# A hybrid attention and state-space layer on eight cores: feature-major queries and gates, keys beside queries, values beside the first gate

### What is the reference?

```python
u = rms_norm(x, norm_mix)                                  # 512 x 2048
q, k, v, qi, ki, wi, s_in, g_a, g_b = split(u @ w_in)      # 1024,256,256,1024,64,16,512,2048,2048 columns
y_a = sparse_attention(q, k, v, qi, ki, wi, rel_bias)      # top 128 keys by sum_h wi * relu(qi @ ki)
y_b = s5_branch(s_in, ...)                                 # complex diagonal scan over tokens, then GLU
z = sigmoid(g_a) * (y_a @ w_branch_a) + sigmoid(g_b) * (y_b @ w_branch_b)
x = x + z @ w_out
x = x + cross_attention(rms_norm(x), rms_norm(mem), ...)   # 256 memory tokens, 4 heads
x = x + conv_ffn(rms_norm(x), w_up, conv_w, conv_b, w_down)
out = rms_norm(x, norm_final)
```

### What does the change do?

- Query, gate and branch products (`q`, `ga`, `gb`, `wa`, `wb`) become feature-major: the weight columns are the stationary operand (two halves of 64 output rows), the 66 tokens the moving one. Six blocks of features share a bank. The window is multiplied by the norm once instead of each result, and the turning of the queries and of the merged branches goes away.
- The stream begins with `s`; a unit with two key tiles goes before each pair of query units, and one with two value tiles before each pair of first-gate units. The key tiles hold `ki`, `wi` and `k`.
- The state-space chain gets buffers of its own (`spin`, `xs`, two states). VectorE makes the turning factors that GpSimd made; GpSimd makes the low parts of every second `m` unit. The chain's last two quarters and the gelu move into the `m` pass.
- The ring has seven slots instead of eight. The loads of later units are no longer mixed with the last `m` units.

```diff
-RING = 8
+RING = 7
+HALF_P = P // 2
+PER_BANK = 6
+PARTS = [range(j * PER_BANK, min((j + 1) * PER_BANK, KD)) for j in range(3)]
+KEYS = ID + IH + KVH * P
-STREAM = ([("kv", ID + IH + 2 * KVH * P)] * KD + [("s", SPLIT)] * (KD // 2) + [("q", WIDE)] * KD
-          + [("ga", WIDE)] * KD + [("gb", WIDE)] * KD + [("m", SPLIT)] * KD
+STREAM = [("s", SPLIT)] * (KD // 2)
+for _ in range(KD // 2):
+    STREAM += [("keys", 2 * KEYS), ("q", WIDE), ("q", WIDE)]
+for _ in range(KD // 2):
+    STREAM += [("values", 2 * KVH * P), ("ga", WIDE), ("ga", WIDE)]
+STREAM += ([("gb", WIDE)] * KD + [("m", SPLIT)] * KD
...
-_next = END["m"] + AHEAD
-LOADS += list(range(AT["m"] + MEM_RING, AT["m"] + MIXED))
-for _u in range(AT["m"] + MIXED, END["m"]):
-    LOADS += [_u, _next]
-    _next += 1
 LOADS += [u for u in range(RING, len(STREAM)) if u not in LOADS]
...
+            def feature_unit(name, k, rhs, banks, ready=lambda j: None):
+                units = len(UNITS[name])
+                w = need(UNITS[name][k])
+                for j, blocks in enumerate(PARTS):
+                    if k == 0:
+                        ready(j)
+                    for b in blocks:
+                        at = (b - blocks.start) * WIN
+                        for h in range(2):
+                            c = b * P + h * HALF_P
+                            ins = mm(banks[j][h * HALF_P:(h + 1) * HALF_P, at:at + WIN], w[:, c:c + HALF_P], rhs(k),
+                                     k == 0 and b == blocks.start, k == units - 1 and b == blocks.stop - 1)
+                    if k == units - 1 and j < len(PARTS) - 1:
+                        ins.then_inc(sem(f"{name}_set"), 1)
+                ins.then_inc(sem("units_done"), 1)
...
-            run("q", AT["q"], KD, 1, T, window_set, left, ready=q_ready,
-                side={0: [s5_turn(0)], 1: [turn_s, s5_past(0)], 2: [s5_drive(0)], 3: [turn_wi], 12: [s5_out(0)],
-                      13: [s5_turn(1)], 15: [s5_past(1)]})
+            q_jobs = {0: [turn_s, turn_b], 6: [s5_turn(0)], 7: [s5_past(0)], 8: [s5_drive(0)], 9: [s5_turn(1)], 13: [s5_past(1)]}
+            for k in range(KD):
+                if k % 2 == 0:
+                    keys_unit(k // 2)
+                feature_unit("q", k, window_at, q_bank, q_ready)
+                for job in q_jobs.get(k, ()):
+                    job()
...
-            run("ga", AT["ga"], KD, 1, T, window_set, right,
-                side={2: [s5_drive(1)], 6: idx[0:2], 7: idx[2:4], 8: [s5_out(1), s5_turn(2)], 9: [s5_past(2)] + idx[4:6],
-                      10: idx[6:8], 11: idx[8:10], 12: idx[10:12], 13: [s5_drive(2), add_heads]})
+            ga_jobs = {0: [turn_wi, s5_out(0), s5_turn(2)], 1: [s5_drive(1)] + idx[0:2], 2: idx[2:5], 3: idx[5:8], 4: idx[8:11],
+                       5: idx[11:12] + [add_heads], 6: [s5_past(2)], 9: [s5_out(1), s5_turn(3)], 10: [s5_drive(2)],
+                       13: [s5_past(3)]}
+            for k in range(KD):
+                if k % 2 == 0:
+                    values_unit(k // 2)
+                feature_unit("ga", k, window_at, ga_bank, ga_ready)
+                for job in ga_jobs.get(k, ()):
+                    job()
...
-            run("gb", AT["gb"], KD, 1, T, window_set, left,
-                side={1: [s5_out(2), s5_turn(3)], 2: [s5_past(3)], 8: [s5_drive(3)], 9: [spread_mask(0), spread_mask(1)],
-                      10: [spread_mask(2)], 12: [logits(0), logits(1)], 14: [s5_out(3), turn_prob(0), logits(2)],
-                      15: [turn_prob(1)]})
+            gb_jobs = {0: [turn_values], 7: [spread_mask(0), spread_mask(1)], 8: [spread_mask(2)], 10: [logits(0), logits(1)],
+                       13: [turn_prob(0), logits(2)], 14: [turn_prob(1)]}
+            for k in range(KD):
+                feature_unit("gb", k, window_at, gb_bank, gb_ready)
...
             jobs = {0: [weigh(0)], 1: [logits(3)], 3: [turn_prob(2), weigh(1)], 5: [logits(4)], 6: [turn_prob(3)], 7: [weigh(2)],
-                    9: [logits(5)], 10: [turn_prob(4)], 11: [weigh(3)], 13: [turn_prob(5)], 15: [weigh(4)],
-                    18: [weigh(5)], 26: [mem_norms]}
+                    8: [s5_out(2)], 9: [logits(5)], 10: [turn_prob(4), s5_drive(3)], 11: [weigh(3)], 13: [turn_prob(5)],
+                    15: [weigh(4)], 18: [weigh(5)], 22: [s5_out(3)], 26: [mem_norms]}
...
-            run("wa", AT["wa"], HEADS, 1, T, lambda s, k: ya[:, s, k * S:(k + 1) * S], right, ready=wa_ready)
+            for k in range(HEADS):
+                feature_unit("wa", k, lambda i: ya[:, i, :], wa_bank, wa_ready)
...
-            run("wb", AT["wb"], SB, 1, T, lambda s, k: y[:, k, START[s]:START[s] + S], left)
+            for k in range(SB):
+                feature_unit("wb", k, lambda i: y[:, i, :], wb_bank)
...
-            run("wo", AT["wo"], KD, 1, T, lambda s, k: act_z[:, s, k, :], right, ready=turned_rows("z", rows, "merged", 0))
+            pe.wait_ge(sem("merged"), len(PARTS))
+            run("wo", AT["wo"], KD, 1, T, lambda s, k: sig_b[:, k, START[s]:START[s] + S], right)
...
             for u in LOADS:
                 if BEFORE[u] is not None:
                     sp.wait_ge(sem("units_done"), BEFORE[u] + 1)
                 elif SLOT[u] == X_SLOT:
-                    used(sp, "s")
+                    used(sp, "values")
                 elif SLOT[u] == FIRST_S5:
                     sp.wait_ge(sem("gelu_done"), 1)
...
+            mult(window[:, :, :], window[:, :, :], norm[:, FIRST:T].unsqueeze(1).to_broadcast([P, KD, WIN])).then_inc(
+                sem("window_ready"), 1)
...
+            jobs = {0: [(normalise, 0)], 1: [(shift, 3)], 3: [(normalise, 1)], 4: [(state_turn, 2)], 5: [(shift, 4)],
+                    7: [(normalise, 2)], 8: [(keep_y, 2)], 9: [(shift, 5)], 11: [(normalise, 3)], 13: [(mem_squares, 3)],
+                    15: [(mem_low, 3), (normalise, 4)], 16: [(state_turn, 3)], 18: [(normalise, 5)],
+                    22: [(keep_y, 3)], 23: [(gelu, 0)], 24: [(gelu, 1)]}
```

More of the change, by code:

```diff
@@ L112 @@
     _at += _n * P
-END = {n: AT[n] + COUNT[n] for n in AT}
+AT = {n: us[0] for n, us in UNITS.items()}
+END = {n: us[-1] + 1 for n, us in UNITS.items()}
 S5_SLOTS, LATE_SLOTS, MEM_SLOTS = 5, 3, 2
@@ L123 @@
 SLOTS = FIRST_MEM + MEM_SLOTS
-MEM_RING, MIXED = 5, 9
+MEM_RING = 5
 def open_slots(u):
     name = STREAM[u][0]
[L130 to L133, removed]
+    if u < AT["m"]:
+        return range(RING + 1 if u >= END["values"] + RING else RING)
     if name == "m":
@@ L153 @@
 LOADS = list(range(RING, AT["m"])) + sorted(_early, key=lambda u: BEFORE[u])
-_next = END["m"] + AHEAD
-LOADS += list(range(AT["m"] + MEM_RING, AT["m"] + MIXED))
-for _u in range(AT["m"] + MIXED, END["m"]):
-    LOADS += [_u, _next]
-    _next += 1
 LOADS += [u for u in range(RING, len(STREAM)) if u not in LOADS]
-SPLITS = [u for u, (n, _) in enumerate(STREAM) if n in ("kv", "s", "m")]
+SPLITS = [u for u, (n, _) in enumerate(STREAM) if n in ("s", "keys", "values", "m")]
+POOL_LOWS = UNITS["m"][1::2]
+DVE_LOWS = [u for u in SPLITS if u not in POOL_LOWS]
 def layer(nc, wstream, xt, memt, params, xrows, gfinal, b_re, b_im, c_re, c_im, rel, onehot, strips, out):
@@ L230, in layer @@
                  + [x_area[:, i * WIDE:(i + 1) * WIDE] for i in range(MEM_SLOTS)])
-        rest = late[:, more + (LATE_SLOTS - 1) * WIDE:]
+        rest = queries
         oc_rows, oc_t, squares = carve(rest, [SETS * P], [SETS * P], [T])
@@ L288, in layer, with features_of, query_moves, part @@
         rcol = [norm[:, T + j:T + j + 1] for j in range(QT)]
-        rrow = [norm[:, T + QT + s:T + QT + s + 1] for s in range(SETS)]
+        def features_of(banks, j):
+            n = len(PARTS[j])
+            return banks[j][:, 0:n * WIN].rearrange("p (b t) -> p b t", t=WIN)
+        def query_moves(heads, src):
+            own = src[:, :, HALO:WIN].rearrange("p h (s t) -> p h s t", t=S)
+            return ((qt[:, 0:2, heads, :].rearrange("p s h t -> p h s t"), own), (qt[:, 2, heads, :], src[:, :, 0:S]))
+        def part(a, j):
+            return a[:, PARTS[j].start:PARTS[j].stop, :]
+        def memory_keys(h):
+            return mk_bank[h // 2][:, h % 2 * M:(h % 2 + 1) * M]
         fills = {}
@@ L504, in mem_norms, with keys_unit, values_unit @@
                 ended(ins, "mem_norm")
[L507 to L513, removed]
+            def keys_unit(u):
+                w = need_parts(UNITS["keys"][u])
+                for j, at in enumerate(KEYS_AT):
+                    if u == 0 and j == 2:
+                        pe.wait_ge(sem("s_kept"), 1)
+                    for i in range(2):
+                        k, c = 2 * u + i, i * KEYS + at
+                        ins = three(keys_bank[j][:, :], [a[:, c:c + P] for a in w], [a[:, k, :] for a in (x_hi, x_lo)],
+                                    k == 0, k == KD - 1)
+                ins.then_inc(sem("units_done"), 1)
+            def values_unit(u):
+                w = need_parts(UNITS["values"][u])
+                for j in range(KVH):
```

(207 more changed lines are left out.)

528 lines of the change are left out of this document (220 added, 308 removed).

### Where does the old version spend its time?

How to read it: one execution, slowest core, us unless ns; L and a number is a source line. 1 busy time by engine, 2 the same in 40 slices (tenths; PEclk the granted TensorE clock), 3 DMA queues, 4 the chain that set the end, 5 groups by cost and what they waited for, 6 DMA issues and landing times.

```text
span 907.9 us, 15169 instructions; the slowest of 8 cores (901.2 to 907.9 us)
## 1 busy us (share of the span) xinstructions
PE 818.3 (90%) x6688; PEld 356.9 (39%) x6688; DVE 299.6 (33%) x467; ACT 145.0 (16%) x243; POOL 240.7 (27%) x401
## 2 busy tenths in 40 slices
PE   5999999699999999989998799999999999866664
PEld 4787763233333358833225422222222225211111
DVE  5973407528379656321002120123020303200001
ACT  5641123011220154220001110100000000000001
POOL 0788948566757000000000000031130303100000
PEclk9999999788878789999888678899999999999998
DMA  9644779996567647999999767999999999999995
GB/s 268 210 130 155 187 280 289 366 281 249 175 215 262 230 141 233 330 313 331 343 348 335 247 232 282 323 342 345 341 336 338 345 344 329 344 336 344 339 339 187
DMA packets 42841, 257.95 MB, mean 284 GB/s; under 512 B 5048, under 2 KB 5048, under 8 KB 15000
## 3 DMA queue, kind: packets, MB, share of 16 engines
q1 hardware_dynamic: 41040, 252.45, 82.5%
q10 hardware_dynamic: 1736, 4.54, 1.9%
HBM read 255.66 MB, written 1.18 MB: 283 GB/s over the span
## 4 chain that ended last, share of the span: by engine, by line
PE 66%; DMA 18%; DVE 7%; POOL 4%; issue 3%; ACT 1%; ACTq 0%; SPq 0%; DVEq 0%; POOLq 0%
PE bank L347 64%; DMA s_area<-wstream 8%; DMA ring<-wstream 7%; DMA keys_area<-wstream 4%; POOL s_area L1534 2%; PE bank L384 2%; DVE s_area L781 2%; POOL state L1534 1%; DVE s_area L787 1%; DVE s_area L784 1%; DVE acc L1019 0%; DVE ring_parts L816 0%; DVE late L781 0%; ACTq L1287 0%; ACT ring_parts L1265 0%
## 5 line engine op out<-in xcount | busy, mean ns | idle before, releaser
L347 PE MATMUL bank<-ring,window 128*32 128x512 f32 x1104 | 145.5, 676 | 2.6 <-issue 1.7
L1534 POOL TENSOR_TENSOR relu<-late,par 128x1024 f32<-128x1024 f32 (+1 forms) x6 | 16.3, 2715 | 436.9 <-DVE late L791 436.9
L347 PE MATMUL bank<-ring,acc 128*32 128x512 f32 (+1 forms) x1104 | 125.5, 615 | 0.3 <-DVE acc L781 0.3
L1534 POOL TENSOR_TENSOR s_area<-s_area 128x512 f32<-128x512 f32 (+9 forms) x132 | 113.7, 861 | 44.9 <-DVE s_area L984 20.9
L347 PE MATMUL bank<-x_area_parts,ring_parts 128*128 128x256 f32 (+1 forms) x352 | 80.5, 347 | 13.6 <-DVE late_parts L784 11.5
L347 PE MATMUL bank<-s_area,acc 128*32 128x512 f32 (+1 forms) x768 | 84.1, 599 | 0.0
L347 PEld LDWEIGHTS bank<-ring,window 128*32 128x32 f32 x1104 | 38.7, 120 | 95.1 <-issue 94.1
L347 PEld LDWEIGHTS bank<-ring,acc 128*32 128x32 f32 x1104 | 35.8, 114 | 86.3 <-issue 83.9
L347 PE MATMUL bank<-ring_parts,x_area_parts 128*128 128x512 f32 x224 | 65.9, 399 | 1.6 <-DVE s_area L781 1.1
L347 PEld LDWEIGHTS bank<-x_area_parts,ring_parts 128*128 128x128 f32 x352 | 55.9, 195 | 24.9 <-issue 11.2
L787 DVE TENSOR_TENSOR s_rows<-s_rows,bank 128x512 f32<-128x512 f32 x8 | 5.5, 684 | 181.2 <-PE bank L347 181.2
(11 more groups left out here) (246 smaller groups left out, 897.8 us busy)
## 6 DMA issues: line engine op xcount, KB each, us to landing
ring<-wstream SPq DMA_DIRECT2D x118, 1024.0 KB, 16.6
s_area<-wstream SPq DMA_DIRECT2D x46, 1024.0 KB, 21.9
x_area<-wstream SPq DMA_DIRECT2D x26, 1024.0 KB, 16.4
late<-wstream SPq DMA_DIRECT2D x18, 1024.0 KB, 23.0
ring<-wstream SPq DMA_DIRECT2D x24, 512.0 KB, 4.2
keys_area<-wstream SPq DMA_DIRECT2D x9, 1024.0 KB, 23.8
ring<-wstream SPq DMA_DIRECT2D x16, 296.0 KB, 9.3
late<-xt SPq DMA_DIRECT2D x16, 256.0 KB, 11.5
```

The lines of the kernel that those rows point to most:

```text
L347: return nc.tensor.matmul(out_, lhs, rhs, start=start, stop=stop)
L1534: return nc.gpsimd.tensor_tensor(out_, a, b, op)
```

### How fast was the old version?

| what | value |
|---|---|
| time, median of 3 runs | 915.08 us (912.62 to 915.57) |
| the profiled execution | 909.68 us, span of its slowest core 907.9 us |
| spans of the 8 cores | 901.2 to 907.9 us |
| TensorE busy | 818.3 us (90%), 6688 matmuls |
| VectorE, ScalarE, GpSimd busy | 299.6, 145.0, 240.7 us |
| moved by DMA | 257.95 MB, mean 284 GB/s |
| chain that ended last | PE 66%, DMA 18%, DVE 7%, POOL 4% |

### What was expected?

TensorE was taken to bound the kernel until the memory projection ends (near 388 us), the weight stream from 600 us on. The terms summed as 915 - 22 - 8 + 8 = 893 us, 8 in 10 between 866 and 920.

### Faster or slower?

The edit cost 4.0% of the run time.

| | before | after |
|---|---|---|
| time, median | 913.85 us (912.18 to 915.57) | 951.61 us (945.5 to 952.37) |
| ratio, 95% interval | | 1.0398 (1.0349 to 1.0447) |
| span of the slowest core in the profile | 907.9 us | 949.3 us |
| TensorE busy | 818.3 us, 6688 matmuls | 788.7 us, 9052 matmuls |
| VectorE, GpSimd busy | 299.6, 240.7 us | 307.5, 207.0 us |

The account below looks back on a forecast made before the run.

Parts of the forecast that it names:

- The stages behind the memory pass shift with the first part, unit for unit: After the memory projection (near 388 us): whatever the first part saves moves the whole rest forward by the same amount.
- A query or gate unit costs 2.7 us instead of 3.16, 22 us saved: 48 query and gate units: 64 overlapping matmuls of 66 columns replace 24, saving 0.46 us each, 22 us in all.
- What is saved before the memory pass moves everything forward: Up to near 388 us: TensorE bounds, busy 48 to 50 of every 50 us from 200 to 350, so savings carry forward.
- The wait for the last state-space output, 7.9 us, goes because the chain runs beside the memory projection: Last state-space output: its 7.9 us wait for VectorE should go, the chain running later; booked as 8 us saved.
- The ring of seven and two to three units fetched late cost 8 us: Late memory projection, DMA engines idle half the time: seven slots and late-opening state-space area delay two to three units, 8 us.
- The named way to the other side: Query and gate units: weight loads prevent good overlap, 3.6 us each, 21 us lost, about 935 us; 0.23 for slower overall.

### Why the prediction missed

The prediction was 893 us for a kernel that had taken 915 us, and the time became 952 us. The main cause of the slowdown is the order of the work on VectorE: two quarters of the state-space chain and the gelu had been moved into the memory pass (the projection of the memory tokens), in pieces of 13 and 17 us ahead of results that TensorE needs. The pass went from 61 to 90 us on core 7. With the chain's VectorE steps put ahead of the pass and the gelu at its start, and nothing else changed, the pass took 57 us and the kernel 1.0155 (1.0081 to 1.0228) of the time before instead of 1.0398 (1.0349 to 1.0447).

- **The stages behind the memory pass shift with the first part, unit for unit: right, and backward.** From the end of the memory pass to the end it is 517 us before and 521 us after.
- **A query or gate unit costs 2.7 us instead of 3.16, 22 us saved: right in direction, too small.** It costs 2.2 us (64 matmuls, 34.5 ns each, though one lasts 233 ns, so they overlap). This agrees with the Trainium skill, "TensorEngine Tiling (Array Packing)", Tiling Modes, Key Properties, which has the column tiles load and multiply independently of each other. The 3.16 us were a mean over stretches in which the granted clock was 0.8 and 1.00; at 1.00 a unit took 2.6 us before and 2.0 us after. On core 7, TensorE's busy time up to 325 us falls from 301.6 to 255.9 us: 46 us less.
- **What is saved before the memory pass moves everything forward: this step failed first.** The memory pass starts at 329.6 us instead of 330.6 on core 7, and on other cores up to 7 us later. TensorE had been busy all the time only because its work was that long; the 46 us turned into idle time, 69 us of it in the first 325 us where there had been 23. In the second gate (260 to 325 us) the DMA engines are 1.00 busy, where they had been 0.72, so the shorter units come up against the weight stream. Before it the share is 0.44 to 0.57 in three of four windows: the queue that issues the loads waits 181 of the 200 us from 50 to 250 us for TensorE to free a slot, and TensorE waits for others, on the slowest core 14 us for the padded B (a matrix of the state-space chain), behind a load that VectorE waited for; 10 us for a quarter of the chain; 6 us for the queries. With one VectorE instruction moved behind the padded B, the kernel took 1.0264 (1.0207 to 1.0321) instead of 1.0398, 12 us less.
- **The wait for the last state-space output, 7.9 us, goes because the chain runs beside the memory projection: this step has the wrong sign.** The wait did not go. In the pass it became two, of 11.4 and 10.8 us on core 7, where TensorE had waited 2.2 us in all. The rest of the 29 us that the pass grew is 8 us more of busy time: three small matmul jobs of the chain have moved in (5.4 us), and the mean granted clock is 0.85 instead of 0.96 (0.74 on the slowest core). On core 7 it was 0.50, the level of 1.2 GHz, around each of the two waits, and 1.00, the level of 2.4 GHz, between and behind them. The prediction booked the wait as gained and gave no price to what would stand behind the chain in VectorE's in-order queue. VectorE was busy 32 of the 61 us of the pass before and 64 of 90 after, so its busy share alone would not have warned of it.
- **The ring of seven and two to three units fetched late cost 8 us: about the right size, on a wrong reading.** It took the DMA engines to be half idle late in the memory projection. Before the change the share was 0.94 from 350 us to the end of the pass at 391 us, and 0.46 only from 330 to 350 us. Mixing the loads of later units with those of the memory pass again gave a further 0.008 (8 us), from 1.0155 to 1.0072, with overlapping intervals, so that this gain is likely and not shown. For the ring no cost was found: the kernel before with a ring of seven ran at 0.9923 (0.9843 to 1.0003) of its time. In the changed kernel it was not tried.
- **The named way to the other side** (the two halves overlap badly, a unit costs 3.6 us, about 935 us) did not happen. On the slowest core a unit did take 3.6 us at a granted clock of 0.50, shortly after a wait of 10 us, but 2.0 us at 1.00. That this rival's time lay nearer to the measured one is luck; the loss came from waits for VectorE.

With the chain, the loads and the one VectorE instruction all put right, the kernel with the feature-major units takes 0.9884 (0.9840 to 0.9929) of the time before. So the order of VectorE's work and of the loads accounts for the whole loss; the feature-major products do not have to cost anything. Of the 46 us that TensorE saves at most about 11 us reach the end, and how much of these is theirs is open: the smaller ring alone, in the kernel before, measured 0.9923, and the two intervals overlap. That the rest is held back by the second gate, where the DMA engines are full, and by the waits that are left (16 us at the start, 9.5 us for the first quarter of the chain, 8 us for an exponential), was read from the traces and not tried.

The clock's share of the loss was not isolated. The trace shows what a wait does to it: on the slowest core the eight attention matmuls right after the 10 us pause took 2.04 us at a granted clock of 0.50, and eight of the same form at 379.5 us, without a pause before them, 1.23 us at 0.81. The Trainium skill, "TensorE: Matmul & The Clock Gate", Part 1, says that the array's clock is held down unless TensorE has lately been active; the trace agrees with that much, and with the chain's VectorE steps out of the pass the granted clock in it was 1.00.

### What carries over to other kernels?

An engine that is busy all the time is a limit only until its work shrinks: before a saving is booked, look for the stage in which the next limit (here the weight stream) is already full, and for the waits that the long work had hidden. When work is moved into a stage, ask for each in-order queue what stands behind it and who waits for that: 13 us of elementwise steps in one piece cost nothing in a gap of 21 us, and an 11 us wait of TensorE in a stage that lived on short answers from the same engine. An instruction that waits for a load belongs behind everything that does not need the load. And a mean cost per unit that is read from stretches at different clocks is not the cost at full clock.

### What did the runs show of the hardware?

- Float32 matmuls of 66 columns on two groups of 64 output rows run at 34.5 ns each over the stages up to 500 us, although one is recorded with 222 ns (median). The 64 of a unit took 2.09 us at a granted clock of 1.00 and 3.61 us at 0.50. The GLU's product of the same size on 128 output rows took 3.8 us at 1.00, for 32 matmuls.
- Loads of 1 MB alone (after 600 us) moved 331 to 346 GB/s at a DMA share of 0.99 to 1.00. In the second gate, where the bias strips (24 loads of 64 KB) and the memory tokens were fetched as well, it was 292 to 317 GB/s at a share of 1.00.
- A subtraction over 128 x 1024 float32 took 2.4 to 2.5 us on GpSimd in most cases. VectorE needed 1.22 us alone for it, and 2.71 and 3.23 us where GpSimd was making a low part at the same time. The eight scans of a chain quarter took 3.11 us on VectorE alone and 5.15 us with GpSimd's 2.37 us beside them.
